# Moving the bf16 running states to GpSimd, and two kinds of loads to other places in SyncE's order

### What does this kernel compute?

```python
def step(s, inp):                       # branch A, one chunk; s is the running state
    qc, kc, vc, gc = inp
    b = jnp.cumsum(gc, axis=2)
    inter = jnp.einsum('nhtd,nhde->nhte', qc * jnp.exp(b), s)
    ...
    o = inter + jnp.einsum('nhts,nhse->nhte', att, vc)
    s_new = jnp.exp(b_last[:, :, 0, :])[..., None] * s + jnp.einsum(
        'nhsd,nhse->nhde', kc * jnp.exp(b_last - b), vc)
    return s_new, o

def pool_mix(xp, hist, n_prev, w_mix, scale):      # branch B
    full = jnp.concatenate([hist, xf], axis=1)
    cs = cumsum(full)                   # trailing means over windows of 2, 4, 8, 16, minus the token
    ...

for l in range(DEPTH):                  # prompt and samples, the same weights
    hp, sp, histp, _ = mixer_block(hp, ...); hp = ffn_block(hp, ...)
    hs, ss, hists, vs = mixer_block(hs, ..., state_gla[l], state_pool[l], ...); hs = ffn_block(hs, ...)
```

### Which lines change?

For tiles p = 0 to 11 GpSimd makes the bf16 states `Sb` from the running states `U`, with the same waits that ScalarE had; tiles 12 to 14 stay on ScalarE. In layer 0 the store of block 0's gated output comes behind the load of row tile 16. The load of the samples' history (`hst`) moves from behind the store of block 3's gated output to the state update of tile 11, and its transposes (step hist) from place 5 to 6.4 of the mixer steps of block 0. The weights held back are now loaded at the step hist, once the history has landed and the samples' gated output is stored. The first `rep` load moves ahead of the table. Three constants are set anew.

```diff
-RS = -1.56
+RS = -1.63
-CUT = (14, 7, 13, 25)
+CUT = (14, 7, 13, 24)
-... MB0 = 4.76
+... MB0 = 5.21
-        pool = [(4.5, [("tok", b)]), (5, [("hist",)])] + ...
+        pool = [(4.5, [("tok", b)]), (6.4, [("hist",)])] + ...
 # TensorE, step O, and VectorE, step U
-                        pe.wait_ge(*ACT.at((l, "S", p - 1, h2)))
+                        pe.wait_ge(*(POOL if p < 13 else ACT).at((l, "S", p - 1, h2)))
 # ScalarE
-                elif s == "S" and a[0] < 15:
+                elif s == "S" and 11 < a[0] < 15:
 # GpSimd
-            if n < number[l, "ga", 0] or (l, "HS") in passed:
+            if n < number[l, "ga", 0] or (l, "hist") in passed:
+                elif s == "S" and a[0] < 12:
+                    p, h2 = a
+                    pool.wait_ge(*DVE.at((l, "U", p, h2)))
+                    pool.wait_ge(*PE.at((l, "O", p, h2)))
+                    for q in range(2):
+                        hd = 2 * h2 + q
+                        i = nc.gpsimd.tensor_scalar(out=Sb[hd][:, :], in0=U[hd][:, :], scalar1=eblP[hd][:, p + 1:p + 2], scalar2=None, op0=ALU.mult)
+                        i.then_inc(*POOL.up(key))
-                if s == "HS":
-                    passed.add((l, "HS"))
+                if s == "hist":
+                    pool.wait_ge(*c_in["hst"].at(l))
+                    pool.wait_ge(*goSout.at(l))
+                    passed.add((l, "hist"))
                     while kept:
                         load(kept.pop(0))
 # SyncE
+        put(rep[:, :], rep_d[0], c_in["rep"], 0)
+        def gated_out(l, b):
+            po = 128 if b == 0 else 0
+            last = BLK[b][0] + BLK[b][1] - 2
+            sp.wait_ge(*POOL.at((l, "F", last, 0)))
+            sp.wait_ge(*POOL.at((l, "F", last, 1)))
+            put(H4_d[b][:, :, po:TB[b]], go[b % 2][:, :, 0:TB[b] - po], goout[b % 2], (l, b))
                     put(xt[xbuf(t)][:, :], rows(x_p, x_s, t), xin[xbuf(t)], t)
-                elif s == "mixc":
-                    if l == 1:
-                        sp.wait_ge(*DVE.at((0, "wsS")))
+                    if t == 16:
+                        gated_out(0, 0)
+                elif s == "mixc" and l == 1:
+                    sp.wait_ge(*DVE.at((0, "wsS")))
                     put(rep[:, :], rep_d[l], c_in["rep"], l)
+                elif s == "U" and a == [11, 1]:
+                    sp.wait_ge(*PE.at((l, "O", 11, 1)))
+                    sp.wait_ge(*PE.at((l, "U", 11, 1)))
+                    for hf in range(2):
+                        put(hst[0:120, hf, :], spool[l, hf * 8:(hf + 1) * 8].rearrange("i r c -> (i r) c"), c_in["hst"], l)
                 elif s == "H4":
                     b = a[0]
-                    po = 128 if b == 0 else 0
-                    last = BLK[b][0] + BLK[b][1] - 2
-                    sp.wait_ge(*POOL.at((l, "F", last, 0)))
-                    sp.wait_ge(*POOL.at((l, "F", last, 1)))
-                    put(H4_d[b][:, :, po:TB[b]], go[b % 2][:, :, 0:TB[b] - po], goout[b % 2], (l, b))
+                    if l > 0 or b > 0:
+                        gated_out(l, b)
                     if b == 3:
-                        sp.wait_ge(*PE.at((l, "O", last, 1)))
-                        sp.wait_ge(*PE.at((l, "U", last, 1)))
-                        for hf in range(2):
-                            put(hst[0:120, hf, :], spool[l, hf * 8:(hf + 1) * 8].rearrange("i r c -> (i r) c"), c_in["hst"], l)
                         put(pool_s[l][:, 0:7, :], spool[l][:, 8:15, :], poolout, l)
```

More of the change, by code:

```diff
@@ L57 @@
 HT0, HT1 = 1.83, 4
-RS = -1.56
+RS = -1.63
 SK, ST, S0, SE = -2.33, 0.34, 5.15, 2.21
-CUT = (14, 7, 13, 25)
-MP0, MP1, ML0, ML1, MR0, MR1, MRL, MB0, MB1, MB2, MB3 = 4.89, 1.6, 0.5, 1.62, -0.48, 5.36, 0.75, 4.76, 0.55, 6.71, 10.7
+CUT = (14, 7, 13, 24)
+MP0, MP1, ML0, ML1, MR0, MR1, MRL, MB0, MB1, MB2, MB3 = 4.89, 1.6, 0.5, 1.62, -0.48, 5.36, 0.75, 5.21, 0.55, 6.71, 10.7
 XA, XB, XC, GR, GP = 2.63, 3.32, 0.85, 1.18, 7.51
@@ L192, in mixer @@
     if b == 0:
-        pool = [(4.5, [("tok", b)]), (5, [("hist",)])] + [(MB0 + MB1 * g, [("pool", b, g)]) for g in range(3)]
+        pool = [(4.5, [("tok", b)]), (6.4, [("hist",)])] + [(MB0 + MB1 * g, [("pool", b, g)]) for g in range(3)]
         pool += [(MB2 + g, [("poolS", b, g)]) for g in range(4)] + [(MB3, [("pool", b, 3)])]
@@ L1327, in dve_program @@
                     else:
-                        dve.wait_ge(*ACT.at((l, "S", p - 1, h2)))
+                        dve.wait_ge(*(POOL if p < 13 else ACT).at((l, "S", p - 1, h2)))
                     for q in range(2):
```

### What did one profiled run look like?

How to read it: one execution, slowest core, us unless ns; L and a number is a source line. 1 busy time by engine, 2 the same in 40 slices (tenths; PEclk the granted TensorE clock), 3 DMA queues, 4 the chain that set the end, 5 groups by cost and what they waited for, 6 DMA issues and landing times.

```text
span 2458.3 us, 38708 instructions; the slowest of 8 cores (2445.7 to 2458.3 us)
## 1 busy us (share of the span) xinstructions
PE 2322.1 (94%) x13226; PEld 1214.1 (49%) x13226; DVE 1293.2 (53%) x2278; ACT 1027.4 (42%) x2050; POOL 262.5 (11%) x324
## 2 busy tenths in 40 slices
PE   6788879999999999999999997999999999999998
PEld 3444445554544545444445543555454454545453
DVE  3567756443447544535565666754434563545455
ACT  4765464322224433333556666632222343333345
POOL 1112335100000000000011222530000000000000
PEclk9989989999999999999999998999999999999999
DMA  9225753526244212214172256162342620312102
GB/s 191 51 63 148 167 109 92 128 78 138 82 130 115 44 35 35 41 29 76 71 163 74 88 138 131 64 143 103 78 121 103 155 52 11 59 25 45 35 32 115
DMA packets 110233, 218.53 MB, mean 89 GB/s; under 512 B 13627, under 2 KB 84795, under 8 KB 97722
## 3 DMA queue, kind: packets, MB, share of 16 engines
q0 software_dynamic: 16032, 78.46, 19.1%
q1 hardware_dynamic: 94010, 137.60, 16.9%
HBM read 239.89 MB, written 55.05 MB: 120 GB/s over the span
## 4 chain that ended last, share of the span: by engine, by line
PE 82%; DMA 6%; DVE 5%; ACT 4%; issue 2%; POOL 0%; SPq 0%; DVEq 0%; ACTq 0%; POOLq 0%
PE ps L563 43%; PE ps L874 12%; PE ps L814 9%; PE ps L571 5%; PE ps L835 4%; PE ps L869 4%; DMA wring<-w_ch 3%; DMA hst<-spool 2%; PE ps L579 1%; DMA xt<-xp 1%; DVE tmp L1350 1%; PE ps L727 1%; DVE pt L1426 0%; DMA Sf<-sgla 0%; DVE h L1200 0%
## 5 line engine op out<-in xcount | busy, mean ns | idle before, releaser
L563 PE MATMUL ps<-hn,wring 128*128 128x384 bf16 (+1 forms) x6400 | 1281.9, 348 | 5.2 <-DMA wring<-w_ch 2.0
L563 PEld LDWEIGHTS ps<-hn,wring 128*128 128x128 bf16 x6400 | 624.3, 98 | 557.1 <-issue 11.9
L1537 DVE TENSOR_TENSOR h<-h,ps 128x512 f32<-128x512 f32 x364 | 249.9, 687 | 353.5 <-PE ps L874 352.1
L1169 ACT ACTIVATE ps<-ps 128x384 f32<-128x384 f32 (+1 forms) x320 | 165.6, 518 | 537.3 <-PE ps L563 537.3
L1152 ACT ACTIVATE sg<-ps 128x384 f32<-128x384 f32 (+1 forms) x240 | 128.0, 533 | 451.5 <-PE ps L563 321.4
L1597 POOL DMA_DIRECT2D wring<-w_ch x72 | 38.8, 543 | 1553.8 <-PE ps L563 631.4
L571 PE MATMUL ps<-wring,hn 128*128 128x512 bf16 x816 | 200.3, 399 | 4.6 <-ACT v L966 2.7
L1469 DVE TENSOR_TENSOR tmp<-sg,ps 128x384 f32<-128x384 f32 (+1 forms) x160 | 97.2, 608 | 154.5 <-PE ps L814 152.4
L1177 ACT ACTIVATE a<-ps 128x384 bf16<-128x384 f32 (+1 forms) x320 | 164.8, 529 | 0.0
L874 PE MATMUL ps<-wring,a 128*128 128x512 bf16 x624 | 155.6, 379 | 1.0 <-DVE h L1537 1.0
L814 PE MATMUL ps<-OBs,wring 128*128 128x384 bf16 (+1 forms) x640 | 143.8, 347 | 0.0
(11 more groups left out here) (178 smaller groups left out, 2362.2 us busy)
## 6 DMA issues: line engine op xcount, KB each, us to landing
wring<-w_ch POOLq DMA_DIRECT2D x72, 1024.0 KB, 11.6
Sf<-sgla SPq DMA_DIRECT2D x64, 256.0 KB, 3.3
gla_s<-Sf SPq DMA_DIRECT2D x64, 256.0 KB, 2.5
H4s<-H_d SPq DMA_DIRECT2D x12, 768.0 KB, 5.8
OBs<-OB_d SPq DMA_DIRECT2D x12, 768.0 KB, 7.5
h_d<-h SPq DMA_DIRECT2D x17, 512.0 KB, 3.6
h<-h_d SPq DMA_DIRECT2D x17, 512.0 KB, 10.9
xt<-xp SPq DMA_DIRECT2D x16, 512.0 KB, 7.7
```

What stands on the lines that cost most here:

```text
L563: i = nc.tensor.matmul(ps[:, 0:TB[b]], w[:, kt, col0:col0 + 128], hn(b)[:, kt, :], start=kt == 0, stop=kt == KT - 1)
L1169: nc.scalar.activation(out=psum(key)[:, 0:T], in_=psum(key)[:, 0:T], func=AF.Relu).then_inc(*ACT.up((l, "pos", n, m)))
L1537: nc.vector.tensor_tensor(out=o, in0=o, in1=psum((*key, bank_of)), op=ALU.add).then_inc(*DVE.up((*key, i)))
```

### How long did it take before?

| | |
|---|---|
| median of 3 runs | 2456.81 us |
| profiled execution, its own time | 2459.35 us |
| span of the profile, slowest core | 2458.3 us |
| TensorE busy | 2322.1 us (94%) |
| VectorE, ScalarE, GpSimd busy | 53%, 42%, 11% |
| mean granted TensorE clock of that core | 0.986 |

### What happened to the run time?

Change in run time: -0.57%.

The changed kernel takes 2442.53 us (median of 4 runs) where the kernel before takes 2457.68 us beside it; the ratio is 0.9943, with a 95% interval of 0.993 to 0.9956, or 11 to 17 us less. The forecast was 2433 us, 24 us less. Where disturbed runs push a median up, only the ratio is given, because it leaves them out.

The account below looks back on a forecast made before the run. TensorE was taken to bound the kernel; 25.5 us of named waits plus 6.2 us of slow clock make 31.7 us, less a quarter coming back leaves 24 us, so 2433 us, range 2415 to 2449 us.

Parts of the forecast that it names:

- TensorE bounds the kernel: Whole kernel: TensorE is busy 2322.1 of 2458.3 us, so only 136 us of gaps and their slow clock can be won.
- The late row tile: Layer 0: TensorE's waits of 5.1 us at the gate's matmul and 2.7 us at the v projection were to go.
- The wait of 17.7 us for the history: At the transposes of the samples' history, once per layer, TensorE's wait for that load, 17.7 us in all, was to go.
- A quarter of the sum of 31.7 us: Samples' chain through VectorE, GpSimd and transfers: a quarter of 31.7 us was to come back, leaving a gain of 24 us.
- The slow clock behind the gaps: Behind the two loads' gaps, TensorE ran at 0.87, 0.57 and 0.72 of full speed; 6.2 us were to be won.
- One scaled cast on GpSimd: Making the bf16 states: one operation was to last about ScalarE's 508 ns, by GpSimd's 635 ns for twice the elements.
- The states were counted as neutral: Moving 96 of 120 bf16 state operations to GpSimd takes 49 us off ScalarE; nothing was counted for it.
- The slower kernel through GpSimd's single order: States queue with samples' casts on GpSimd: 2 us at each of 24 tiles, about 2481 us; slower by over 2%: 0.03.

### Why was the prediction right in direction and too high in size?

The kernel became 14 us faster (ratio 0.9943, 0.993 to 0.9956), where 24 us were forecast; the range, 2415 to 2449 us, holds the 2442.53 us measured. The main cause of the gain is that two late loads stopped holding TensorE: a row tile in layer 0 (8 us) and the samples' history in both layers (6 to 8 us). The later place of the history's transposes and the new constants were not run alone; the two loads already add up to the gain. The main cause of the shortfall, as far as the runs show it, is that the wait for the history had hidden VectorE's pooling of block 0, which holds TensorE once the wait is gone: with most of it left out, the changed kernel took 8 us less, the kernel before 4 us less.

- TensorE bounds the kernel, and only its gaps can be won. That held: the waits for the history and the row tile went, and no work was taken off TensorE.
- The late row tile was forecast at 7.8 us of waits, plus some clock. That held in size. With the order of the row tiles alone changed, the kernel took 0.9967 of before (0.9954 to 0.998), 8 us less. On the slowest core, in the stretch from 120 to 130 us, TensorE was busy for 3.66 us at a granted clock of 0.62 before, and for 9.75 us at 1.00 after.
- The wait of 17.7 us for the history was to go because the load no longer stands behind a store in SyncE's order. It went, and with the load alone issued earlier it went too (0.9966). But the store was only half of the reason. With the load left behind the store and only the held-back weights loaded later, the history landed in 5.1 to 6.6 us in place of 14.2 to 22.9, and the wait was gone as well. What had made the landing slow were three weight loads of 1 MB each, issued at the same moment from GpSimd's queue (at 309.90 us, the history at 310.54, core 4). The Trainium skill, "DMA: Bandwidth & Descriptors", section "Queues, rings and completion order", says that each DMA engine takes turns between queues, a packet at a time; the landing times of before, with both queues busy, agree with it. The change made both moves, the earlier load and the later weights, and either one was enough to end the wait.
- A quarter of the sum of 31.7 us was to come back, through the samples' chain of VectorE, GpSimd and transfers. This is the step that failed: over half came back, and the chain named was not the main one. Either move alone took the whole wait of 17.7 us and won only 6 us (0.9974) or 8 us (0.9966). In the changed kernel TensorE waits 5.1 us at the norm's sum in each layer, because VectorE pools block 0 for 8.8 us and makes a state update ahead of the squares that the sum needs. With the pooling moved behind the state update the kernel won nothing (0.9948): half of the squares still stood behind it, and the wait was 5.2 us. With most of the pooling left out, the changed kernel fell from 0.9943 to 0.991 of before, about 8 us, with no such wait and a clock of 1.00 in the stretch; the same left out of the kernel before won 4 us (0.9983). The pooling had run while TensorE stood for the history, so the forecast booked as gain a time in which VectorE still had work that TensorE needed. This accounts for some 4 us of the 10 between forecast and result; how the rest divides stays open. With the earlier load alone, the norm's sums waited no longer than before (8.0 us against 7.2); there the history's transposes waited 4.7 us for ScalarE.
- The slow clock behind the gaps was to give back 6.2 us. It gave back about 1 us. Its cost, TensorE's busy time multiplied by the missing share of the clock, fell at the row tile from 3.5 to 2.3 us on the mean of the eight cores. Behind the history it stayed, at 2.8 us in layer 0 and at 2.9 and then 3.2 us in layer 1, because a gap is still there: on the slowest core TensorE ran at 0.57 from 340 to 345 us before and at 0.58 after. With most of the pooling left out as well, it was 0.3 and 0.4 us.
- One scaled cast on GpSimd was to last about as long as ScalarE's 508 ns, by the 635 ns of GpSimd's cast of twice the columns. It took 1051 ns. Another operation's time was taken for this one's: a plain cast multiplies nothing. GpSimd's multiplication by a constant, in the trace of the kernel before, took 540 ns for 128 columns and 1264 ns for 384, which puts 256 columns at 902 ns by estimate. The Trainium skill, "GPSIMD Engine Reference", section "4.1 Engine selection", calls elementwise work with one input roughly line-rate on GpSimd; the trace differs for this form, at 1051 ns for 256 columns against 646 ns for a plain cast of 512 and 508 ns for the same scaled cast on ScalarE, and the measurement decides.
- The states were counted as neutral for the time. They carried no gain that the runs can show: with them back on ScalarE the kernel took 0.9925 of before (0.9912 to 0.9938), against 0.9943 (0.993 to 0.9956) with the whole change. The slower kernel through GpSimd's single order that the prediction named did not come, though its mechanism is seen: the wait for the samples' casts rose from 3.8 to 11.4 us on the mean of the cores, and was back at 2.4 to 5.8 us with the states on ScalarE. That shows as 4 us at most, and TensorE's idle time was the same, 111 us with them back and 110 with the whole change (mean of the six cores with all matmuls), so other waits took the place of this one.

### What carries over to other kernels?

Before the whole of a wait is booked as gain, look at what the other engines do during it: work that another engine finishes under the wait can be the next limit. Moving it about in that engine's order helps only if everything that the waiting engine needs comes in front of it; here half of the squares did not, and the wait stayed at 5.2 us. Where a small load is late, compare its landing time with that of the same load in a quiet stretch before blaming its place in the queue; here large loads beside it made it slow, and it was enough to hold those back or to issue the small one well ahead of them. Take the time of an operation on another engine from the same form of operation; a plain cast does not give the time of a multiplication. And compare a wait's name over the cores: where matmuls are missing from a trace, it can name the wrong instruction and the wrong engine.

### What did the runs show of the hardware?

- A scaled cast with a scalar per partition, 128x256 from f32 to bf16, takes 1051 ns on GpSimd on the mean (912 ns at the least), where a plain cast of 128x512 takes 646 ns. Multiplication by a constant, f32, takes 540 ns for 128 columns and 1264 ns for 384 there, so a multiplication is slow there without a scalar per partition too.
- Loads of 240 KB, two per layer, land 14.2 to 22.9 us after their issue with three loads of 1 MB in flight from GpSimd's queue (kernel before, slowest core), and in 2.8 to 4.0 us without them (changed kernel, slowest core).
- VectorE's operations with two inputs in SBUF were longer beside busy GpSimd: in the changed kernel, core 3, a first sum of the pooling (128x270, L1426) took 0.95 us at 317.86 us, while GpSimd's gating ran from 317.36 to 319.82, and 0.44 us at 320.57 us, while GpSimd only issued loads. The Trainium skill, "SBUF — State Buffer", section "Who interferes with whom", tells of one port pair that the two engines share under a lock; these two times agree with it. No run isolated this.
